# Attention of a hybrid encoder layer: the division by the row sums moved behind the values product, the sums spread by TensorE, and cache keys copied by VectorE

## The chip, the cores and the metric

One Trainium2 chip, one of its cores. The metric is the device time of one execution in microseconds (us); a lower time is better. The engines are TensorE (PE, with its weight loads as PEld), VectorE (DVE), ScalarE (ACT), GpSimd (POOL) and the DMA queues, each of which runs its own instructions in order and waits on semaphores for the others. PSUM is the memory that PE writes its products to.

## What is computed

The reference is one step of a layer with two token mixers, attention over a band of chunks and a gated delta rule, followed by an MLP. The change touches the attention alone:

```
# prompt: 1024 frames, 8 heads of 64; chunks of 64; each reads its chunk and the 8 before
sc = einsum('blhd,bmhd->bhlm', qc, kb) * scale + bias      # bias by clipped distance
sc = where(valid, sc, -inf)
p  = softmax(sc, axis=-1)
out = einsum('bhlm,bmhd->blhd', p, vb)
# sample: 8 streams of 16 frames, each reads its 512 cached keys and its own 16
p  = softmax(einsum('blhd,bmhd->bhlm', q, concat(cache_k, k)) * scale + bias)
out = einsum('bhlm,bmhd->blhd', p, concat(cache_v, v))
```

All of it is in 32-bit floats.

## The kernel before

The program is a row of stages with a barrier between them: norm and transposes of the input, the input projection, attention (`stage_attention`), the delta rule, and a tail with output projections and the MLP. The attention stage begins by turning values, keys and the bias (to about 634 us), and then runs a loop of steps over softmax rows, which this document is about.

A *block* is nine steps: the eight heads (positions 0 to 7) of 128 prompt frames, and the *stream* (position 8), 128 rows made of the eight heads of one stream's 16 frames. There are 8 blocks (0 to 7), 72 units. A head of block b reads min(b + 1, 5) tiles of 128 keys, a stream five. Heads come in pairs, one in each half of the array's rows.

For a unit u the work goes through these operations:

- *scores* (PE, L908 for a pair of heads, L919 and L922 for a stream) into one of two PSUM tiles `S`;
- the *reduction* (DVE, L815; L823 and L828 for a stream): bias added, the result written to a ring of five tiles `s`, the row maximum to `nmax`;
- the *exponential* (ACT, L780), in place, with the row sums collected in `rsum`;
- reciprocal and *scaling* (DVE, L836 and L839, function `recip`): the probabilities are multiplied by one over their row's sum;
- the *transpose* (PE, L931, `turn`) into the single PSUM tile `TR`, and its *eviction* (ACT, L753, `turned`) into a ring of four tiles `p_t`;
- *values* (PE, L957 for a pair, L971 for a stream) into the single PSUM tile `O`, and the copy of `O` (DVE, L845 and L849, function `out`).

Beside them the cached keys of the coming stream are turned: PE transposes 128 columns of them (L945) into the single PSUM tile `TK`, and ACT copies that to `a_k_cache_t` (L767). The stream's result, which stands with frames on the wrong axis, is turned through `TK` too (PE L940, ACT L760 and L761).

The order is written out: each engine walks the same list of steps `st`. At step st PE issues the scores of unit st (a pair's at its even position), the transpose of unit st - 3, the values of unit st - 5 (a pair's at its odd position), and then a transpose for the side jobs: cache keys at positions 3 to 6, the stream's result at position 7. So the values of a block's heads 4 and 5 fall in step 1 of the next block, of heads 6 and 7 in step 3, of the stream in step 4, and of heads 0 to 3 of the block itself in steps 6 and 8. DVE issues at step st the reductions, the copies of q for a stream (L863, position 7), then the copy of `O` for unit st - 6, then reciprocal and scaling for unit st - 1. ACT issues the eviction for unit st - 3, the copies of the side jobs, then the exponential of unit st. `O`, `TR` and `TK` are one tile each: PE writes them again only when they have been read (semaphores `av_read`, `tr_read`, `tk_read`). In steps 0, 2 and 4 the copy of `O` stands behind two reductions, since DVE's list has them first.

Of the kernel before, what the change touches and what calls it, by code (L numbers as in the profile page):

```python
# [14 lines left out]
ALU = mybir.AluOpType  # L15
# [5 lines left out]
P = 128  # L21
# [40 lines left out]
def sems(env, tag, *names):  # L62

    made = [env.nc.alloc_semaphore(name=f"{tag}_{n}") for n in names]
    env.sems += made
    return made
# [485 lines left out]
def stage_attention(env):  # L552
# [15 lines left out]
    far_made, = sems(env, "a", "far_made")  # L568
    ext_made, pre_made, pre_a, pre_d, bias_made, saved = sems(
        env, "a", "ext_made", "pre_made", "pre_read_act", "pre_read_dve", "bias_made", "saved")  # L570
    s_made, s_read, s_part, p_made, p_scaled = sems(
        env, "a", "s_made", "s_read", "s_part", "p_made", "p_scaled")
    tr_made, tr_read, av_made, av_read, r_made, qd_made, tk_made, tk_read = sems(
        env, "a", "tr_made", "tr_read", "av_made", "av_read", "r_made", "qd_made", "tk_made", "tk_read")
    with ExitStack() as c:
        def sb(name, shape):
            return c.enter_context(nc.sbuf_tensor("a_" + name, shape, F32))
# [22 lines left out]
        s = [sb(f"s{i}", [P, KEYS]) if i < 3 else nc.alloc_sbuf_tensor_at(  # L600
            f"a_s{i}", [P, KEYS], F32, offset=late + 4 * KEYS * (i - 3)) for i in range(SR)]
        assert late + 8 * KEYS <= env.c_at + 16 * T
        nmax, rsum, rinv = sb("nmax", [P, SR]), sb("rsum", [P, SR]), sb("rinv", [P, SR])
        part = sb("part", [P, 1])
        pt = [sb(f"p_t{i}", [P, KEYS]) if i < 2 else nc.alloc_sbuf_tensor_at(
            f"a_p_t{i}", [P, KEYS], F32, offset=env.ob_at + 4 * KEYS * (i - 2)) for i in range(4)]
# [134 lines left out]
        @block.scalar  # L741
        def _(act):
            for n in range(0, NPRE, 2):
                pre_read(act, n, lambda d, x: act.activation(d, x, ACT.Copy), pre_a)

            def turned(u):
                n = keys_of(u)[2] * P if prompt(u) else KEYS
                act.wait_ge(tr_made, u + 1)
                if u == 2:
                    act.wait_ge(saved, 16 * 6)  # L750
                if u >= 4:
                    act.wait_ge(av_made, group(u - 4) + 1)
                act.activation(pt[u % 4][:, 0:n], TR[:, 0:n], ACT.Copy).then_inc(tr_read, 1)  # L753

            def side_out(j):
                kind, x = j
                act.wait_ge(tk_made, side[j] + 1)
                if kind == "X":
                    stood = TK[:, 0:P].rearrange("p (j w q) -> p j w q", w=2, q=TS)
                    act.activation(env.oa[0:64, :, TP + TS * x:TP + TS * (x + 1)], stood[0:64, :, 0, :], ACT.Copy)  # L760
                    act.activation(env.oa[64:P, :, TP + TS * x:TP + TS * (x + 1)], stood[64:P, :, 1, :], ACT.Copy  # L761
                                   ).then_inc(tk_read, 1)
                else:
                    b, pair = divmod(x, 4)
                    if b >= 2:
                        act.wait_ge(s_made, stream(b - 2) + 1)
                    act.activation(kt[b % 2][:, pair, :], TK[:, :], ACT.Copy).then_inc(tk_read, 1)  # L767

            for st in range(STEPS):
                if 0 <= st - 3 < NU:  # L770
                    turned(st - 3)
                for j in side_jobs(st):
                    side_out(j)
                if st < NU:
                    n = keys_of(st)[2] * P if prompt(st) else KEYS
                    act.wait_ge(s_read, st + 1)
                    if st >= SR:
                        act.wait_ge(r_made, st - SR + 1)
                    x = s[st % SR][:, 0:n]
                    act.activation(x, x, ACT.Exp, scale=-1.0, bias=nmax[:, st % SR:st % SR + 1],  # L780
                                   accum_out=rsum[:, st % SR:st % SR + 1]).then_inc(p_made, 1)

        @block.vector
        def _(dve):
# [43 lines left out]
                    dve.tensor_tensor_reduce(x[:, REACH:KEYS], ps[:, REACH:KEYS], bias_own[:, P - TS - TS * b:2 * P - TS - TS * b], -SC, part[:, 0:1],  # L828
                                             ALU.add, ALU.min, least).then_inc(s_read, 1)

            def recip(u):
                r = u % SR
                dve.wait_ge(p_made, u + 1)
                if u >= SR:
                    dve.wait_ge(p_scaled, u - SR + 1)
                dve.reciprocal(rinv[:, r:r + 1], rsum[:, r:r + 1]).then_inc(r_made, 1)  # L836
                dve.wait_ge(r_made, u + 1)
                x = s[r][:, 0:keys_of(u)[2] * P if prompt(u) else KEYS]
                dve.tensor_scalar(x, x, rinv[:, r:r + 1], None, ALU.mult).then_inc(p_scaled, 1)  # L839

            def out(u):
                dve.wait_ge(av_made, group(u) + 1)
                if prompt(u):
                    b, h = divmod(u, STEP)
                    dve.tensor_copy(env.oa[:, h // 2, b * P:(b + 1) * P], O[:, 0:P]).then_inc(av_read, 1)  # L845
                else:
                    if u >= STEP:
                        dve.wait_ge(tk_made, side["X", u // STEP - 1] + 1)
                    dve.tensor_copy(so[:, :], O[:, 0:P]).then_inc(av_read, 1)  # L849

            for st in range(STEPS):
                if st < NU and (st % STEP % 2 == 0 or not prompt(st)):
                    soft(st)
                    if prompt(st):
                        soft(st + 1)
                if st + 1 < NU and not prompt(st + 1):
                    b = (st + 1) // STEP
                    if n_qd == 2:
                        dve.wait_ge(qd_made, 2)
                    if b >= 2:  # L860
                        dve.wait_ge(s_made, stream(b - 2) + 1)
                    for half in range(2):
                        dve.tensor_copy(qd[b % 2][64 * half:64 * half + 64, :, TS * half:TS * half + TS],  # L863
                                        q[64 * half:64 * half + 64, :, TP + TS * b:TP + TS * (b + 1)]
                                        ).then_inc(qd_made, 1)
                    n_qd += 2
                u = st - 6
                if 0 <= u < NU and (u % STEP % 2 or not prompt(u)):
                    out(u)
                u = st - 1  # L870
                if 0 <= u < NU:
                    recip(u)

        @block.tensor
        def _(pe):
# [50 lines left out]
            def turn(u):  # L926
                if u:
                    pe.wait_ge(tr_read, u)
                pe.wait_ge(p_scaled, u + 1)
                for i in range(keys_of(u)[2] if prompt(u) else 5):  # L930
                    last = pe.transpose(TR[:, i * P:(i + 1) * P], s[u % SR][:, i * P:(i + 1) * P], env.ident[:, :])  # L931
                last.then_inc(tr_made, 1)
# [16 lines left out]
            def values_pair(u):  # L949
# [5 lines left out]
                for i in range(n):  # L955
                    for w in range(2):
                        last = pe.matmul(O[AD * w:AD * w + AD, 0:P],  # L957
                                         vt[:, k0 // P + i, (h + w) * AD:(h + w + 1) * AD],
                                         pt[(u + w) % 4][:, i * P:(i + 1) * P], start=i == 0, stop=i == n - 1)
                last.then_inc(av_made, 1)  # L960

            def values_stream(u):
# [1542 lines left out]
```

## Time and profile before

| what | value |
|---|---|
| median of 3 runs (lowest, highest) | 2085.84 us (2085.04, 2090.85) |
| the profiled execution | 2090.87 us, span 2089.2 us |
| PE busy | 1956.8 us (94%) |
| PEld busy | 1763.6 us (84%) |
| DVE busy | 735.5 us (35%) |
| ACT busy | 633.4 us (30%) |
| POOL busy | 603.0 us (29%) |
| attention loop | from 634 to 832 us of the span |

Busy time is the sum of the lengths of an engine's instructions; the lengths of neighbours can overlap by some hundredths. The page cuts the span in 40 slices of 52 us; PE is at nine tenths or more in the input projection and in the tail, and between five and nine where attention and the delta rule run. The attention loop is a tenth of the span. In its first block PE and the others stand still from 642 to 658 us for the DMA queue that stores keys and values.

### The profile page before, as it was taken

The page shows a single profiled execution, that of the slowest core. Times are in us where ns is not written, and L with a number is a line of the kernel's source. Part 1 is how long each engine was busy: PE and PEld are TensorE (multiplying, and loading weights), DVE is VectorE, ACT ScalarE, POOL GpSimd, SP SyncE. Part 2 cuts the span into 40 slices and gives each one's busy share as a digit, 9 for nine tenths or more (in the row PEclk, how much of TensorE's full clock was granted, in tenths as well). Part 3 has the DMA queues.
Part 4 walks back from the last instruction along what each step waited for, and adds up shares of the span by engine and source line. Part 5 has one row for each costly group of instructions (what it writes and reads, how often), then busy time and mean ns, then how long its engine had stood idle before and what let it go on. Part 6 is the DMA issues. An engine that isn't in the chain of part 4 may idle for free. (4 is left out here: it accounts for less than half of the span.)

```text
span 2089.2 us, 34075 instructions
## 1 busy us (share of the span) xinstructions
PE 1956.8 (94%) x13954; PEld 1763.6 (84%) x13954; DVE 735.5 (35%) x1467; ACT 633.4 (30%) x1239; POOL 603.0 (29%) x466
## 2 busy tenths in 40 slices
PE   4999999999995888798979999999999999999998
PEld 3899999999993566577779878999999999999996
DVE  3111577211113665365564246222222222222225
ACT  5110123110003665344354235322222222222222
POOL 8012111121110000445244333333332333333333
PEclk7999999999996999799999999999999999999999
DMA  4222222622216321231044422211111111111123
GB/s 117 61 88 94 82 88 85 232 97 88 93 53 199 122 82 32 72 103 43 28 132 147 135 71 91 61 41 49 51 43 41 41 41 51 41 41 41 41 69 154
DMA packets 159271, 169.18 MB, mean 81 GB/s; under 512 B 14187, under 2 KB 130043, under 8 KB 159150
## 3 DMA queue, kind: packets, MB, share of 16 engines
q1 hardware_dynamic: 152814, 141.52, 22.2%
q10 hardware_dynamic: 6336, 25.96, 3.1%
q8 instruction: 87, 1.43, 0.3%
q14 instruction: 34, 0.28, 0.0%
HBM read 126.84 MB, written 40.55 MB: 80 GB/s over the span
## 5 line engine op out<-in xcount | busy, mean ns | idle before, releaser
L2271 DVE TENSOR_TENSOR t_acc<-t_acc,t_B 128x512 f32<-128x512 f32 x252 | 173.3, 688 | 540.8 <-PE t_B L2364 540.8
L116 PE MATMUL i_ps<-x_hi,i_w_lo 128*128 128x384 f32 x1056 | 353.4, 335 | 0.0
L116 PE MATMUL i_ps<-x_lo,i_w_hi 128*128 128x384 f32 x1056 | 353.3, 335 | 0.0
L116 PE MATMUL i_ps<-x_hi,i_w_hi 128*128 128x384 f32 x1056 | 353.2, 334 | 0.0
L2351 PE MATMUL t_B<-t_merged_hi,t_wm_lo 128*128 128x384 f32 x768 | 257.0, 335 | 1.0 <-POOL t_wm_lo L1976 1.0
L2351 PE MATMUL t_B<-t_merged_hi,t_wm_hi 128*128 128x384 f32 x768 | 256.6, 334 | 0.0
L2351 PE MATMUL t_B<-t_merged_lo,t_wm_hi 128*128 128x384 f32 x768 | 256.6, 334 | 0.0
L106 POOL TENSOR_TENSOR i_w_lo<-i_w_raw,i_w_hi 128x1024 fp32r<-128x1024 f32 x44 | 104.9, 2385 | 443.1 <-ACT i_w_hi L101 443.1
L1976 POOL TENSOR_TENSOR t_wm_lo<-t_raw,t_wm_hi 128x1024 fp32r<-128x1024 f32 x49 | 118.7, 2422 | 296.1 <-ACT t_wm_hi L2051 296.1
L116 PEld LDWEIGHTS i_ps<-x_hi,i_w_lo 128*128 128x128 f32 x1056 | 198.7, 188 | 0.0
L116 PEld LDWEIGHTS i_ps<-x_lo,i_w_hi 128*128 128x128 f32 x1056 | 198.7, 188 | 0.0
L116 PEld LDWEIGHTS i_ps<-x_hi,i_w_hi 128*128 128x128 f32 x1056 | 198.7, 188 | 0.0
L2010 POOL TENSOR_TENSOR t_f_lo<-t_f,t_f_hi 128x384 fp32r<-128x384 f32 x96 | 97.3, 1014 | 212.7 <-ACT t_f_hi L2150 212.7
L462 DVE COPY i_out<-i_ps 128x384 f32<-128x384 f32 x84 | 46.8, 558 | 300.0 <-PE i_ps L116 300.0
L101 ACT ACTIVATE i_w_hi<-i_w_raw 128x1024 fp32r<-128x1024 f32 x44 | 46.6, 1062 | 347.1 <-PE i_ps L116 347.0
L2051 ACT ACTIVATE t_wm_hi<-t_raw 128x1024 fp32r<-128x1024 f32 x49 | 51.4, 1051 | 316.6 <-PE t_B L2364 314.6
L2351 PEld LDWEIGHTS t_B<-t_merged_hi,t_wm_lo 128*128 128x128 f32 x768 | 144.2, 188 | 1.8 <-POOL t_wm_lo L1976 1.3
L2351 PEld LDWEIGHTS t_B<-t_merged_lo,t_wm_hi 128*128 128x128 f32 x768 | 144.2, 188 | 0.6
L2351 PEld LDWEIGHTS t_B<-t_merged_hi,t_wm_hi 128*128 128x128 f32 x768 | 144.1, 188 | 0.0
L2364 PE MATMUL t_B<-t_wm_hi,t_f_lo 128*128 128x512 f32 x306 | 121.2, 396 | 0.0
L2364 PE MATMUL t_B<-t_wm_hi,t_f_hi 128*128 128x512 f32 x306 | 120.1, 393 | 0.0
L2364 PE MATMUL t_B<-t_wm_lo,t_f_hi 128*128 128x512 f32 x306 | 120.0, 392 | 0.0
(321 smaller groups left out, 3405.6 us busy)
## 6 DMA issues: line engine op xcount, KB each, us to landing
proj<-i_out ACTq DMA_DIRECT2D x44, 576.0 KB, 2.8
i_w_raw<-in_w_in SPq DMA_DIRECT2D x44, 512.0 KB, 3.8
t_raw<-in_w_up SPq DMA_DIRECT2D x32, 512.0 KB, 4.4
t_raw<-in_w_down SPq DMA_DIRECT2D x32, 512.0 KB, 3.6
t_gates<-proj SPq DMA_DIRECT2D x48, 192.0 KB, 2.6
a_k_cache<-in_cache_attn_k SPq DMA_DIRECT2D x8, 1024.0 KB, 5.4
a_v_cache<-in_cache_attn_v SPq DMA_DIRECT2D x8, 1024.0 KB, 5.2
d_c<-proj SPq DMA_DIRECT2D x3, 1536.0 KB, 7.2
```

The source lines that it names most:

```text
L101: act.activation(w.hi[s][:, :, :], w.raw[s][:, :, :], ACT.Copy).then_inc(w.hi_made, 1)
L106: pool.tensor_tensor(w.lo[s][:, :, :], w.raw[s][:, :, :], w.hi[s][:, :, :].bitcast(F32), ALU.subtract).then_inc(w.lo_made, 1)
L116: last = pe.matmul(out, a[s][:, c, :], b[:, c, tokens], start=k == 0, stop=k == n - 1)
L462: dve.tensor_copy(st[s][:, g * TG:(g + 1) * TG], ps[3 * s + g][:, 0:TG]).then_inc(free, 1)
L1976: pool.tensor_tensor(flat(lo), flat(raw[n % 2]), flat(h).bitcast(F32), ALU.subtract).then_inc(lo_made, 1)
L2010: pool.tensor_tensor(f_lo[j % 2][a][:, group(g)], f[e % 2][:, :], f_hi[j % 2][a][:, group(g)].bitcast(F32), ALU.subtract).then_inc(f_lo_ma ...
L2051: act.activation(flat(made_in(key)[0]), flat(raw[n % 2]), ACT.Copy).then_inc(hi_made, 1)
L2271: dve.tensor_tensor(a, a, B[(ND * j + d) % 4][:, :], ALU.add).then_inc(added, 1)
L2351: last = pe.matmul(B[5 + e % 3][:, 0:TG], p_[:, cc, :], q_[:, cc, group(g)], start=n == 0, stop=n == 3 * DC - 1)
L2364: done = pe.matmul(B[(ND * min(i, NP_ - 2) + d) % 4][:, :], p_[:, tile(t)], q_[:, cols], start=first and n == 0, stop=last and n == 5)
```

## The change

The probabilities are no longer scaled. `recip` is gone; PE transposes the exponentials as they are, and ACT's exponential waits for the result that used its slot of `rsum`, which is now a ring of eight. Behind the values of a pair PE adds two matmuls (L955 of the changed kernel): the weights are a head's column of row sums, repeated over 64 columns, the moving operand is the identity, so that columns 128 to 255 of `O` hold, in the rows of each head, the sum of every frame. DVE's `out` then takes the reciprocal of that 128 x 128 piece into `rinv` and multiplies the result by it on the way out of `O`. For a stream the rows of `O` are the rows of the softmax, so there one column of reciprocals is taken from `rsum` and used as a scalar. The copies out of `TK` move from ACT's list to DVE's (function `side_out`), at the end of each step.

```diff
-        nmax, rsum, rinv = sb("nmax", [P, SR]), sb("rsum", [P, SR]), sb("rinv", [P, SR])
+        nmax, rsum, rinv = sb("nmax", [P, SR]), sb("rsum", [P, NR_]), sb("rinv", [P, P])
...
-                for j in side_jobs(st):
-                    side_out(j)
                 if st < NU:
                     n = keys_of(st)[2] * P if prompt(st) else KEYS
                     act.wait_ge(s_read, st + 1)
-                    if st >= SR:
-                        act.wait_ge(r_made, st - SR + 1)
+                    if st >= NR_:
+                        act.wait_ge(av_read, group(st - NR_) + 1)
...
-            def recip(u):
...
-                dve.reciprocal(rinv[:, r:r + 1], rsum[:, r:r + 1]).then_inc(r_made, 1)
-                dve.wait_ge(r_made, u + 1)
-                x = s[r][:, 0:keys_of(u)[2] * P if prompt(u) else KEYS]
-                dve.tensor_scalar(x, x, rinv[:, r:r + 1], None, ALU.mult).then_inc(p_scaled, 1)
-
             def out(u):
                 dve.wait_ge(av_made, group(u) + 1)
+                g = group(u)
+                if g:
+                    dve.wait_ge(av_read, g)
                 if prompt(u):
                     b, h = divmod(u, STEP)
-                    dve.tensor_copy(env.oa[:, h // 2, b * P:(b + 1) * P], O[:, 0:P]).then_inc(av_read, 1)
+                    dve.reciprocal(rinv[:, :], O[:, P:2 * P]).then_inc(r_made, 1)
+                    dve.wait_ge(r_made, g + 1)
+                    dve.tensor_tensor(env.oa[:, h // 2, b * P:(b + 1) * P], O[:, 0:P], rinv[:, :], ALU.mult).then_inc(av_read, 1)
                 else:
+                    dve.wait_ge(p_made, u + 1)
+                    dve.reciprocal(rinv[:, 0:1], rsum[:, u % NR_:u % NR_ + 1]).then_inc(r_made, 1)
+                    dve.wait_ge(r_made, g + 1)
                     if u >= STEP:
                         dve.wait_ge(tk_made, side["X", u // STEP - 1] + 1)
-                    dve.tensor_copy(so[:, :], O[:, 0:P]).then_inc(av_read, 1)
+                    dve.tensor_scalar(so[:, :], O[:, 0:P], rinv[:, 0:1], None, ALU.mult).then_inc(av_read, 1)
+
+            def side_out(j):
...
+                    dve.tensor_copy(kt[b % 2][:, pair, :], TK[:, :]).then_inc(tk_read, 1)
...
-                u = st - 1
-                if 0 <= u < NU:
-                    recip(u)
+                for j in side_jobs(st):
+                    side_out(j)
...
-                pe.wait_ge(p_scaled, u + 1)
+                pe.wait_ge(p_made, u + 1)
...
+                for w in range(2):
+                    last = pe.matmul(O[AD * w:AD * w + AD, P:2 * P], rsum[:, (u + w) % NR_:(u + w) % NR_ + 1].to_broadcast([P, AD]),
+                                     env.ident[:, :], start=True, stop=True)
                 last.then_inc(av_made, 1)
```

DVE in steps 4 and 5 of a block with five key tiles, before, from the second reduction on (`a_TK` and `a_O` are the PSUM tiles, in brackets the semaphores waited for; L845 copies heads 6 and 7, L849 the stream):

```order
L815 ISA a_s4_1608,a_nmax<-a_S1,a_bias 128x640 [waits a_p_made,a_far_made,a_tr_made,a_s_made]
L815 ISA a_nmax 128x1
L845 COPY oa_ob<-a_O 128x128 [waits a_av_made]
L836 RECIPROCAL a_rinv<-a_rsum 128x1 [waits a_p_scaled,a_p_made]
L839 TENSOR_SCALAR a_s2<-a_s2,a_rinv 128x640 [waits a_r_made]
L849 COPY a_stream_out_1606<-a_O 128x128 [waits a_tk_made,a_av_made]
L836 RECIPROCAL a_rinv<-a_rsum 128x1 [waits a_p_scaled,a_p_made]
L839 TENSOR_SCALAR a_s3_1607<-a_s3_1607,a_rinv 128x640 [waits a_r_made]
```

The same stretch in the changed kernel (L822 and L824 read `O` for the pair, L827 and L831 for the stream, L844 copies cache keys):

```order
L799 ISA a_s4_1608,a_nmax<-a_S1,a_bias 128x640 [waits a_p_made,a_far_made,a_tr_made,a_s_made]
L799 ISA a_nmax 128x1
L822 RECIPROCAL a_rinv<-a_O 128x128 [waits a_av_read,a_av_made]
L824 TENSOR_TENSOR oa_ob<-a_O,a_rinv 128x128 [waits a_r_made]
L844 COPY a_k_cache_t0<-a_TK 128x512 [waits a_s_made,a_tk_made]
L827 RECIPROCAL a_rinv<-a_rsum 128x1 [waits a_p_made,a_av_read,a_av_made]
L831 TENSOR_SCALAR a_stream_out_1606<-a_O,a_rinv 128x128 [waits a_tk_made,a_r_made]
L844 COPY a_k_cache_t0<-a_TK 128x512 [waits a_s_made,a_tk_made]
```

The reading of `O` has become two operations of 128 x 128, both scalings have left, and two key copies stand between and behind.

PE from the scores of the first stream to the next block, before (L919 and L922 scores of the stream, L957 values of heads 2 and 3, L908 scores of the next pair):

```order
L919 MATMUL a_S<-a_k_cache_t,a_q_diag 32x512 x4
L922 MATMUL a_S<-k,a_q_diag 32x128 x4
L931 MATMUL a_TR<-ident,a_s 128x128
L957 MATMUL a_O<-a_p_t_1609,a_v_tok 64x128
L957 MATMUL a_O<-a_p_t_1610,a_v_tok 64x128
L908 MATMUL a_S<-k,q 128x256 x2
```

And in the changed kernel, from the same scores on:

```order
L913 MATMUL a_S<-a_k_cache_t,a_q_diag 32x512 x4
L916 MATMUL a_S<-k,a_q_diag 32x128 x4
L925 MATMUL a_TR<-ident,a_s 128x128
L951 MATMUL a_O<-a_p_t_1609,a_v_tok 64x128
L951 MATMUL a_O<-a_p_t_1610,a_v_tok 64x128
L955 MATMUL a_O<-ident,a_rsum 64x128 x2
L902 MATMUL a_S<-k,q 128x256 x2
```

Two matmuls have come between the values and the next scores; the rest keeps its order.

## Rows read from the trace of the kernel before

**Rows 1.** Busy time by stretch (us, instructions), granted clock in parts of full speed.

```profile
core 0: us, PE busy (x) PEld busy (x) DVE busy (x) ACT busy (x) POOL busy (x), PEclk, DMA share, GB/s
660.00:684.00 24.00, 20.84 (x138) 11.37 (x140) 10.30 (x49) 11.43 (x36) 0.00 (x0) 0.59 0.27 90
762.00:788.00 26.00, 21.70 (x240) 15.41 (x244) 16.12 (x52) 16.80 (x34) 0.00 (x0) 1.00 0.25 83
```

**Rows 2.** Timeline of PE, two plain steps: start, length, [idle before].

```profile
751.08 0.77 PE L931 MATMUL a_TR<-ident,a_s 128*128 128x128 f32 x5
752.64 0.77 PE L931 MATMUL a_TR<-ident,a_s 128*128 128x128 f32 x5 [0.79 <-ACT a_p_t L753]
753.34 1.31 PE L957 MATMUL a_O<-a_p_t,a_v_tok 128*64 128x128 f32 x20
754.58 1.35 PE L908 MATMUL a_S<-k,q 64*128 64x512 f32 x8
```

**Rows 3.** Timeline of ACT, the eviction between two transposes.

```profile
751.88 0.70 ACT L753 ACTIVATE a_p_t<-a_TR 128x640 f32<-128x640 f32 x1 [1.33 <-PE a_TR L931]
```

**Rows 4.** Timeline of DVE, the same two steps.

```profile
751.18 0.82 DVE L815 CUSTOM_DVE_ANT_0 a_s<-a_S,a_bias 128x640 f32<-128x640 f32 x1 [1.38 <-PE a_S L908]
...
752.68 0.28 DVE L845 COPY oa_ob<-a_O 128x128 f32<-128x128 f32 x1
752.88 0.15 DVE L836 RECIPROCAL a_rinv<-a_rsum 128x1 f32<-128x1 f32 x1
753.07 0.55 DVE L839 TENSOR_SCALAR a_s<-a_s,a_rinv 128x640 f32<-128x640 f32 x1
```

**Rows 5.** Timelines of DVE and PE, step 4 of block 4.

```profile
738.28 0.28 DVE L845 COPY oa_ob<-a_O 128x128 f32<-128x128 f32 x1
...
738.67 1.08 PE L971 MATMUL a_O<-a_v_cache,a_p_t 128*32 128x128 f32 x32 [1.22 <-ACT a_p_t L753]
```

**Rows 6.** Timelines of ACT, PE and DVE, steps 4 to 7 of block 4.

```profile
740.59 0.60 ACT L767 ACTIVATE a_k_cache_t<-a_TK 128x512 f32<-128x512 f32 x1 [2.40 <-PE a_TK L945]
...
741.24 0.66 PE L945 MATMUL a_TK<-ident,a_k_cache 128*128 128x128 f32 x4
...
745.37 0.40 DVE L863 COPY a_q_diag<-q 64x64 f32<-64x64 f32 x2
```

**Rows 7.** DVE by line and shape: count, busy us, mean ns, idle before.

```profile
L836 DVE RECIPROCAL a_rinv<-a_rsum 128x1 f32<-128x1 f32 x72 | 11.4, 158 | 40.0 <-ACT a_s L780 39.8
...
L1506 DVE TENSOR_TENSOR d_dd<-d_dd,d_B 128x128 f32<-128x128 f32 x18 | 4.7, 287 | 3.0 <-PE d_B L1663 2.5
...
L739 DVE COPY a_k_out<-a_S 128x512 f32<-128x512 f32 x3 | 2.1, 692 | 0.5 <-PE a_S L887 0.5
...
L1464 DVE RECIPROCAL d_vec<-d_vec 128x8 f32<-128x8 f32 x4 | 0.8, 203 | 0.1
...
L1464 DVE RECIPROCAL d_vec<-d_vec 128x4 f32<-128x4 f32 x1 | 0.2, 179 | 0.0
```

**Rows 8.** DVE and PE, block 4 step 1, block 2 step 3.

```profile
728.80 0.29 DVE L845 COPY oa_ob<-a_O 128x128 f32<-128x128 f32 x1
...
729.24 1.09 PE L957 MATMUL a_O<-a_p_t,a_v_tok 128*64 128x128 f32 x16
...
690.84 0.28 DVE L845 COPY oa_ob<-a_O 128x128 f32<-128x128 f32 x1
...
691.81 0.66 PE L957 MATMUL a_O<-a_p_t,a_v_tok 128*64 128x128 f32 x8
```

**Rows 9.** Timeline of PE, values with two key tiles, what follows.

```profile
681.31 0.66 PE L957 MATMUL a_O<-a_p_t,a_v_tok 128*64 128x128 f32 x8
681.90 0.66 PE L945 MATMUL a_TK<-ident,a_k_cache 128*128 128x128 f32 x4
```

**Rows 10.** PE and one stretch of the stage after attention.

```profile
966.85 0.63 PE L1745 MATMUL d_B<-ident,d_o 128*128 128x128 f32 x4 [1.28 <-DVE d_o L1565]
968.45 1.07 PE L1606 MATMUL d_B<-d_sq,pick 128*32 128x256 f32 x16 [0.97 <-DVE oa_ob L1573]
...
964.00:970.00 6.00, 3.75 (x92) 2.82 (x88) 3.87 (x9) 1.02 (x4) 1.62 (x1) 1.00 0.02 4
```

More of the change, by code:

```diff
@@ L570, in stage_attention @@
         env, "a", "ext_made", "pre_made", "pre_read_act", "pre_read_dve", "bias_made", "saved")
-    s_made, s_read, s_part, p_made, p_scaled = sems(
-        env, "a", "s_made", "s_read", "s_part", "p_made", "p_scaled")
+    s_made, s_read, s_part, p_made = sems(env, "a", "s_made", "s_read", "s_part", "p_made")
     tr_made, tr_read, av_made, av_read, r_made, qd_made, tk_made, tk_read = sems(
         env, "a", "tr_made", "tr_read", "av_made", "av_read", "r_made", "qd_made", "tk_made", "tk_read")
+    NR_ = 8
     with ExitStack() as c:
@@ L753, in turned @@
                 act.activation(pt[u % 4][:, 0:n], TR[:, 0:n], ACT.Copy).then_inc(tr_read, 1)
[L755 to L767, printed above, removed]
             for st in range(STEPS):
@@ L776, in _ @@
                     act.wait_ge(s_read, st + 1)
-                    if st >= SR:
-                        act.wait_ge(r_made, st - SR + 1)
+                    if st >= NR_:
+                        act.wait_ge(av_read, group(st - NR_) + 1)
                     x = s[st % SR][:, 0:n]
                     act.activation(x, x, ACT.Exp, scale=-1.0, bias=nmax[:, st % SR:st % SR + 1],
-                                   accum_out=rsum[:, st % SR:st % SR + 1]).then_inc(p_made, 1)
+                                   accum_out=rsum[:, st % NR_:st % NR_ + 1]).then_inc(p_made, 1)
         @block.vector
@@ L829, in soft @@
                                              ALU.add, ALU.min, least).then_inc(s_read, 1)
-            def recip(u):
[L832 to L835, printed above, removed]
-                dve.reciprocal(rinv[:, r:r + 1], rsum[:, r:r + 1]).then_inc(r_made, 1)
-                dve.wait_ge(r_made, u + 1)
-                x = s[r][:, 0:keys_of(u)[2] * P if prompt(u) else KEYS]
-                dve.tensor_scalar(x, x, rinv[:, r:r + 1], None, ALU.mult).then_inc(p_scaled, 1)
@@ L847, in out @@
                     if u >= STEP:
                         dve.wait_ge(tk_made, side["X", u // STEP - 1] + 1)
-                    dve.tensor_copy(so[:, :], O[:, 0:P]).then_inc(av_read, 1)
+                    dve.tensor_scalar(so[:, :], O[:, 0:P], rinv[:, 0:1], None, ALU.mult).then_inc(av_read, 1)
+            def side_out(j):
+                kind, x = j
+                dve.wait_ge(tk_made, side[j] + 1)
+                if kind == "X":
+                    stood = TK[:, 0:P].rearrange("p (j w q) -> p j w q", w=2, q=TS)
+                    dve.tensor_copy(env.oa[0:64, :, TP + TS * x:TP + TS * (x + 1)], stood[0:64, :, 0, :])
+                    dve.tensor_copy(env.oa[64:P, :, TP + TS * x:TP + TS * (x + 1)], stood[64:P, :, 1, :]).then_inc(tk_read, 1)
+                else:
+                    b, pair = divmod(x, 4)
+                    if b >= 2:
+                        dve.wait_ge(s_made, stream(b - 2) + 1)
+                    dve.tensor_copy(kt[b % 2][:, pair, :], TK[:, :]).then_inc(tk_read, 1)
```

## The prediction

> **What bounds the kernel now.** I began with the busy table of the attention stage [rows 1]. In the stretch at the upper clock PE is busy 21.70 of 26.00 us, DVE and ACT some 16 each: PE sets the pace, with holes. Then I read the three engines' timelines over two plain steps [rows 2 to 4]. PE runs scores (754.58), a transpose of five tiles (.70), a hole of .79, another transpose, values (1.24), scores again: 4.78 us from one values to the next such point. The hole is the one TR tile: the transpose ends at 751.85, ACT starts to evict at 751.88 and takes .70; ACT was idle, so the hole is not ACT being late. DVE meanwhile starts the two softmax reductions when the scores are there (751.18), at 752.68 copies the previous results out of O (.28), and then takes two reciprocals and two scalings. PE's next values, at 753.34, need that copy; it ended at 752.96, and with .11 us for the signal (copy end 738.56, PE start 738.67 in [rows 5]) PE could have gone at 753.07. So the copy has .27 us to spare there, and none in step 4: the values of the stream at 738.67 start the moment the copy is read, after a hole of 1.22 us. The profile puts that hole down to ACT, which is one of the things waited for; the copy, behind two reductions, ended last of them, .11 us before PE started.
>
> **What the change removes.** Seventy-two reciprocals of one column and as many scalings (.15 and .55 us each [rows 4]) leave DVE, and PE's transposes then wait for the exponentials alone. DVE waited for PE's scores before the reductions, not the other way round (1.38 us idle for them ahead of 751.18 [rows 4]), and the transposes come three steps behind. I count this removal at nothing. ACT loses the copies of cache keys, .60 each [rows 6], and was not the bound: nothing either.
>
> **What it puts in O's way.** Releasing O takes a copy of .28 now. Afterwards it takes a reciprocal of 128x128 out of O, then a multiplication of 128x128, and PE's next values wait for both. The multiplication has a row, 287 ns [rows 7]. The reciprocal has none at this size. One column takes 158 ns, four 179, eight 203 [rows 7]: about 6 ns for each further element, against 287 ns for the whole multiplication. Lower bound: it streams like the copy, .29 us. Upper bound: the steepest pair of rows, one to four columns, 7.0 ns each, gives .158 + 127 x .007 = 1.05. I take 6 ns, since the pair of four and eight columns is the nearest to 128 that there is: .158 + 127 x .006 = .92 us. The gap from a reciprocal's end to the dependent operation is .04 (753.03 to 753.07). O is then released .92 + .04 + .29 - .29 = .96 us later than today.
>
> The Trainium skill (VectorE: DVE Perf Modes, section "First, the fixed hardware budget") says that Reciprocal is an iterative divide with a repeat count of 8; with the 0.96 GHz of its section "Specifications" an estimate is 128 x 8 / 0.96 = 1.07 us on top of the fixed part, some 1.2 us, against .92 by the rows. By that the sum below would be about 35 us in place of 28.6. The rows agree that a reciprocal's element costs several times another operation's, at three quarters of that price.
>
> Now the places where PE waits for O, a block being nine steps (eight heads and the stream):
> - Step 1 (values of heads 4 and 5 of the block before). Blocks 1 to 4 have almost no slack: in block 4 the copy ends at 729.09 and the values start at 729.24 [rows 8], .04 beyond the signal. .92 each, 3.7. Blocks 5 to 7 have .27: .69 each, 2.1.
> - Step 3 (heads 6 and 7). Block 2: copy ends 691.12, values 691.81 [rows 8], slack .57, so .39. From block 4 on it is about what the plain steps show, .25: four times .71. Block 3 between them, .55. In block 1 the stream's transposes run at the lower clock and cover it. 3.8.
> - Step 4 (the stream). No slack: 7 x .96 = 6.7.
> - The end, after the last scores: heads 6 and 7, .7, and the last stream values, .96. 1.7.
> Together 17.9 us. After the lengthened release DVE is still free before the next scores, so DVE itself does not become the bound; the wait is a chain, scores, reductions, release, values.
>
> **PE's added work.** Two matmuls for each of 32 pairs, shaped like a values matmul (128 rows, 64 columns of weights, 128 moving), which show as two records each. Values of 8 records take .59 us start to next start [rows 9], of 20 records 1.24 [rows 2]: 12 records in .65, so four in .22. They stand behind the values and before what PE does next, and the holes come elsewhere, so all of it counts: 28 x .22, and four pairs at 1.2 GHz, where I double it (.44): 7.9 us. Between nothing, if they ran beside other work, and .28 a pair, the price of two transposes (.70 for five), 10 us. That the weights are one column repeated has no row.
>
> **Keys copied by DVE.** PE's transposes of cache keys use one bank and wait for its copy. ACT's copy takes .60 and the second transpose (741.24) starts right behind it (ends 741.19) [rows 6]. DVE's copy of this shape takes .69 [rows 7]: .1 later, once at the second transpose and once behind the fourth. In step 7 the two copies of q (.40 [rows 6]), which the stream's scores wait for, now stand behind the fourth key copy: I put .13 more. DVE waits for no key transpose at a time when it has reductions ready, because PE issues the transposes ahead of the scores. The copy of the stream's turned results (step 7) stands before the stream's reduction; that delay falls beside transposes and values. .33 x 8 = 2.6, between nothing and twice. The last stream result gets a reciprocal on the path, .2.
>
> **Sum.** 17.9 + 7.9 + 2.6 + .2 = 28.6 us. The profiled execution took 2090.87 (span 2089.2), the highest of the runs shown being 2090.85 and their median 2085.84. On the profiled one that gives 2119.5, on the median 2114.4. I predict 2114.
>
> **Rivals.**
> 1. The reciprocal streams like a copy (.29): release .33 later. Step 1: 1.3, step 3: .3, step 4: 2.3, end: .4, then the 10.7 of the other terms: 15.1, so 2101. Against it: the slope of the small reciprocals, where four more columns cost 24 ns. Chance .11; in a quarter of it the added matmuls and key copies are hidden too and no change can be told.
> 2. The reciprocal is steeper (1.05 or more): release 1.09 later. Step 1: 6.7, step 3: 4.6, step 4: 7.6, end: 1.9; 20.8 + 10.7 = 31.5, so 2117 or beyond. For it: the pair of one and four columns. Chance .12. By the estimate from the Trainium skill's page above it would be 2121.
> 3. PE's clock falls. The hole in step 4 grows to 2.2 us, and 1.5 us stand in steps 1 and 3. If the grant falls to 1.2 GHz there, and comes back as late as in the first blocks (granted mean .59 from 660 to 684 [rows 1]), some 22 us of PE work a block take 18 longer, of which the holes swallow 4: 14 x 6 blocks, about 2200. Against it: in the next stage PE did .63 us of work between an idle 1.28 and an idle .97, up to 968.45, and the window around it was granted 1.00 [rows 10]. Chance .06.
> 4. ACT sets the pace after all, through the key copies ahead of its exponentials, and taking them off pays: 32 copies of .60 [rows 6], 19 us, less 7.9 for PE, 11 faster: 2075. It decides only where PE waits for an eviction longer than the transpose, signal and eviction themselves take; the .03 us between transpose and eviction [rows 2, 3] speak against it. Chance .03.
> The forecast itself has .68 and its own range, 2109 to 2117.
>
> **How the numbers follow.** About .3% (6 us) is what can be told from no change. Only rival 4 is faster, .03; within .3% is the quarter of rival 1, .03; the rest, .94, is slower. The range for 8 in 10 goes down to rival 1's 2101 and up past rival 2, with a few us for the dearer matmuls and for the clock rising a little later in block 1: 2101 to 2123. Rivals 3 and 4 and the low part of 1 are left out.
>
> **What would show it.** In the profile of the changed kernel the reciprocal from O should read near .92 us; PE's holes before the stream values near 2.2 us and before the values of steps 1 and 3 near .7, where there are none now; the values' matmuls followed by four more records of .06; the granted clock unchanged from 690 on; the stages behind attention as long as before and only starting later. The prediction is wrong if the reciprocal is under .4 or over 1.05 us, if DVE reaches the reductions late, or if the next stages change length.

## The result and the profile after

The changed kernel takes 2126.54 us (median of four runs, 2121.03 to 2131.27) against 2087.46 for the kernel before beside it: a ratio of 1.0173, 95% interval 1.0153 to 1.0193, some 36 us slower (.0173 of 2089, the median of before in the later comparisons). The quotient of the two medians here would be 1.0187; against 2089.78, the median of the 51 later runs of before, it is 1.0176, close to the ratio on record, which this text goes by. The direction was as forecast; the time lies above the predicted 2114 and above the range, which ended at 2123.

The page of the profiled execution of after (2131.27 us) begins so; TensorE is 19 us busier than before, VectorE 14:

```profile
span 2129.6 us, 34196 instructions
PE 1976.1 (93%) x14082; PEld 1780.8 (84%) x14082; DVE 749.7 (35%) x1411; ACT 614.9 (29%) x1191; POOL 603.0 (28%) x466
```

Step 1 of block 5 and step 4 of block 6, from PE's timeline of after (start, length, instruction, idle before it). They answer to [rows 2, 5]:

```profile
771.66 0.77 PE L925 MATMUL a_TR<-ident,a_s 128*128 128x128 f32 x5 [0.80 <-ACT a_p_t L753]
773.12 1.31 PE L951 MATMUL a_O<-a_p_t,a_v_tok 128*64 128x128 f32 x20 [0.69 <-DVE oa_ob L824]
774.24 0.42 PE L955 MATMUL a_O<-ident,a_rsum 128*64 128x128 f32 x4
...
810.49 0.77 PE L925 MATMUL a_TR<-ident,a_s 128*128 128x128 f32 x5
813.47 1.08 PE L968 MATMUL a_O<-a_v_cache,a_p_t 128*32 128x128 f32 x32 [2.21 <-issue]
814.34 0.50 PE L968 MATMUL a_O<-a_v_tok,a_p_t 128*32 128x128 f32 x8
814.77 1.12 PE L939 MATMUL a_TK<-ident,a_k_cache 128*128 128x128 f32 x4
```

Before the values there is now a hole of .69, and before the stream's values one of 2.21 where 1.22 stood. Behind that hole something else is new: the four key transposes take 1.12 us, where the same four took .66 [rows 6].

The release of O in DVE's timeline of after, which answers to [rows 4]:

```profile
777.46 0.95 DVE L822 RECIPROCAL a_rinv<-a_O 128x128 f32<-128x128 f32 x1
778.45 0.29 DVE L824 TENSOR_TENSOR oa_ob<-a_O,a_rinv 128x128 f32<-128x128 f32 x1
```

DVE's groups of after by line and shape (count, busy us, mean ns, idle before), which answer to [rows 7]:

```profile
L822 DVE RECIPROCAL a_rinv<-a_O 128x128 f32<-128x128 f32 x32 | 30.5, 954 | 5.2 <-PE a_O L955 5.0
L844 DVE COPY a_k_cache_t<-a_TK 128x512 f32<-128x512 f32 x32 | 22.1, 691 | 64.0 <-PE a_TK L939 64.0
```

The busy table of after by stretch (us; the granted clock is the column PEclk), first in attention, then the last 25 us of the delta stage:

```profile
core 0: us, PE busy (x) PEld busy (x) DVE busy (x) ACT busy (x) POOL busy (x), PEclk, DMA share, GB/s
706.00:742.00 36.00, 28.43 (x281) 17.76 (x279) 22.68 (x60) 17.86 (x43) 0.00 (x0) 1.00 0.31 112
742.00:747.00 5.00, 4.51 (x31) 3.08 (x32) 0.56 (x3) 1.03 (x3) 0.00 (x0) 0.66 0.01 3
756.00:760.00 4.00, 4.00 (x53) 3.48 (x44) 1.11 (x3) 0.44 (x1) 0.00 (x0) 0.57 0.24 67
814.00:818.00 4.00, 4.00 (x44) 3.28 (x37) 1.27 (x4) 1.01 (x2) 0.00 (x0) 0.57 0.43 121
...
1081.00:1106.00 25.00, 14.50 (x104) 10.85 (x102) 7.70 (x17) 7.12 (x18) 3.35 (x2) 0.50 0.14 40
```

The same table of before for its loop from 680 us on:

```profile
680.00:833.00 153.00, 130.67 (x1393) 88.28 (x1391) 90.42 (x297) 98.67 (x221) 0.76 (x2) 1.00 0.22 76
```

So TensorE was granted the full clock from 680 to 833 us before. After it falls to the lower level, half of it, for a few microseconds four times (the fourth stretch, at 702, is not shown here; the windows of .57 and .66 hold some time at the full clock too).

For the rest I use one measure that a trace gives to .02 us: a *block*, from the first scores of a block to those of the next in PE's timeline. In block 5, where neither kernel loses clock, it is 24.54 us before (749.80 to 774.34) and 28.28 after (768.82 to 797.10): 3.74 more, and the prediction's terms come to 3.57 for it (.69, .71 and .96 for the release, .88 for the matmuls, .33 for the keys). The table holds it for every kernel that ran, with the attention loop (first scores to the first product of the delta stage), the delta stage (from there to the first product of the tail) and the number of stretches at the lower clock that begin between 690 us and 10 us before the end of attention (where PE stands at the barrier). The last two rows are second traces of both kernels.

| kernel | ratio to before (95%) | attention us | block 5 us | stretches | delta stage us |
|---|---|---|---|---|---|
| before | | 199.4 | 24.54 | 0 | 230.7 |
| after | 1.0173 (1.0153 to 1.0193) | 231.5 | 28.28 | 4 | 238.6 |
| e1 copy for the reciprocal | 1.0080 (1.0051 to 1.0108) | 209.1 | 26.28 | 0 | 236.8 |
| e2 keys on ScalarE | 1.0157 (1.0130 to 1.0184) | 231.7 | 27.93 | 3 | 229.4 |
| e3 no spreading matmuls | 1.0160 (1.0135 to 1.0186) | 226.3 | 27.40 | 4 | 231.3 |
| e4 before, copy first | 0.9967 (0.9948 to 0.9987) | 189.3 | 23.25 | 0 | 236.2 |
| e5 after, release first | 1.0065 (1.0049 to 1.0082) | 210.5 | 25.77 | 0 | 230.7 |
| e6 before, keys on VectorE | 1.0033 (1.0018 to 1.0048) | 202.2 | 24.88 | 0 | 236.6 |
| e8 after, hole filled | 1.0177 (1.0142 to 1.0212) | 229.2 | 28.22 | 2 | 237.0 |
| e9 before, values between | 0.9931 (0.9909 to 0.9954) | 181.3 | 22.41 | 0 | 229.6 |
| e10 the same, copy earlier | 0.9914 (0.9896 to 0.9931) | 176.7 | 21.98 | 0 | 230.0 |
| e11 after, values between | 1.0000 (0.9987 to 1.0013) | 193.7 | 24.14 | 0 | 237.7 |
| e12 before again | 1.0003 (0.9990 to 1.0016) | 199.2 | 24.54 | 0 | 230.0 |
| e13 after again | 1.0174 (1.0152 to 1.0196) | 228.6 | 28.28 | 2 | 231.8 |

### The profile page after: what moved, and what is told of

The parts are those of the page before. It is cut to its first block and busy times, and to the rows that moved or that the text cites. A ratio compares the mean times of both kernels' runs of the same rounds, so it can differ in the third digit from the quotient of the medians.

```text
span 2129.6 us, 34196 instructions
## 1 busy us (share of the span) xinstructions
PE 1976.1 (93%) x14082; PEld 1780.8 (84%) x14082; DVE 749.7 (35%) x1411; ACT 614.9 (29%) x1191; POOL 603.0 (28%) x466
```

## The experiments

**The reciprocal (e1).**

```diff
-                    dve.reciprocal(rinv[:, :], O[:, P:2 * P]).then_inc(r_made, 1)
+                    dve.tensor_copy(rinv[:, :], O[:, P:2 * P]).then_inc(r_made, 1)
```

> The kernel after, with a copy of 128x128 in place of the reciprocal out of O (the division is left out; all waits and instructions stand as they do). The copy takes about .29 us in place of .954, so O is released some .66 us earlier. Theory A (the release of O is the loss, the clock's stretches at .6 in attention are chance): steps 1, 3, 4 and the end give back 13 to 14 us, so 2126.5 goes to about 2113, still with some four stretches of about 4 us at a granted .6. Theory B (the longer holes make the clock fall, and that is the part beyond the predicted 28.6): the holes before the stream's values shrink from 2.2 to about 1.55 us, the stretches at .6 go as well, and the time is 2101 to 2107. Theory C (the reciprocal is beside the point, TensorE's added matmuls and the key copies cost nearly all): above 2120.

The kernel of e1 leaves the division out. DVE's group of the copy:

```profile
L822 DVE COPY a_rinv<-a_O 128x128 f32<-128x128 f32 x32 | 9.2, 288 | 6.1 <-PE a_O L955 5.9
```

The copy took 288 ns, .666 less than the reciprocal, and block 5 fell by 2.00 us: three times .666, once for each of the three places where PE waits for O. PE's timeline of e1 at the stream's values:

```profile
769.42 1.08 PE L968 MATMUL a_O<-a_v_cache,a_p_t 128*32 128x128 f32 x32 [1.54 <-ACT a_p_t L753]
```

The busy table of e1 over the loop:

```profile
690.00:845.00 155.00, 128.54 (x1422) 89.98 (x1421) 78.54 (x234) 76.04 (x159) 1.07 (x2) 1.00 0.18 63
```

The hole went from 2.21 to 1.54, and with it every stretch at the lower clock: 1.00 throughout. In time 1.0080 of before is about 2106, inside what theory B named. What is left of the release here, .34 longer than before's, cost .52 of block 5's 1.74 (the rest being the .88 and the .34 below): that is all of .34 in step 4 and, in steps 1 and 3, what the slack of .25 and .27 leaves of it, as the prediction's terms would have it.

**The added matmuls (e3) and the keys (e2, e6).** In e3 these lines go, and the reciprocal takes O's values in place of the sums:

```diff
-                for w in range(2):
-                    last = pe.matmul(O[AD * w:AD * w + AD, P:2 * P], rsum[:, (u + w) % NR_:(u + w) % NR_ + 1].to_broadcast([P, AD]),
-                                     env.ident[:, :], start=True, stop=True)
```

> The kernel after, without the two matmuls per pair that spread the sums; the reciprocal is taken of O's values instead (so the result is not the quotient asked for). Theory A (the added matmuls stand on TensorE's path): 28 x .22 and 4 x .44, about 8 us less: 2118 to 2119. Rival (they run in the hole that the wait for O leaves, and what comes behind them waits anyway): under 2 us less, 2125 or more. If TensorE's granted clock follows its holes, the stretches at .6 in attention stay as they are, since the holes do.

Block 5 fell by .88, four times .22: the price in the prediction, all of it on the path. The stretches stayed, four, each behind a hole of 1.9 to 2.2 us. In time (1.0160 against 1.0173) only some 3 of the forecast 8 us showed (6 by the medians), and the intervals overlap; block 1 of e3 had 15.7 us at the lower clock where after had 7.6.

In e2 `side_out` goes back to ScalarE's list, in e6 the kernel before gets it on VectorE. These are the two places of the call in e6; the first stands in ScalarE's list ahead of the exponential, the second last in VectorE's step, and the function moves with them. e2's diff is the reverse:

```diff
-                for j in side_jobs(st):
-                    side_out(j)
...
+                for j in side_jobs(st):
+                    side_out(j)
```

> The kernel after, with the copies of turned cache keys and of the turned stream result back on ScalarE. The measure is the length of block 5 (first scores to first scores of the next block), 28.28 us in the kernel after at full clock. Theory A (the prediction's term of .33 a block): 27.95, some 2.6 us less in all, about 2124. Theory A2 (the holes of .24 at two places a block behind VectorE's key copies all count): 27.7 or less, 4 us or more in all. Rival (ScalarE's exponentials stand behind the copies and take the gain): 28.28 or more. The release holes of 2.2 us stay, so if these make the clock fall, there are again some four stretches of 3.4 us at the lower clock in attention.

> The kernel before, with only the copies of turned cache keys and of the turned stream result moved to VectorE (its last work in each step). Theory A: block 5 goes from 24.54 to about 24.9, .33 a block and 2.6 us in all, about 2091. Theory A2: .5 to .6 a block, 4 to 5 us. Rival (VectorE is fuller here by its scalings of .55 than in the kernel after, so that the copies come later still): 1 us a block or more, 8 us and more. No theory expects the clock to fall in the blocks from 690 us on.

Block 5 fell by .35 in e2 and grew by .34 in e6: theory A in both. In time e2 (1.0157 against 1.0173) can't be told from after. e6 is 1.0033 (1.0018 to 1.0048), some 7 us, more than the 2.8 by which its attention grew. Its delta stage was in its longer form, which comes below.

**The order on VectorE (e4, e5).** The same move in the kernel before and in the kernel after:

```diff
             for st in range(STEPS):
+                u = st - 6
+                if 0 <= u < NU and (u % STEP % 2 or not prompt(u)):
+                    out(u)
                 if st < NU and (st % STEP % 2 == 0 or not prompt(st)):
                     soft(st)
...
-                u = st - 6
-                if 0 <= u < NU and (u % STEP % 2 or not prompt(u)):
-                    out(u)
```

> The kernel before, with one move in VectorE's step: the copy out of O stands ahead of the two softmax reductions and not behind them. Theory A (TensorE's hole of 1.22 us before the stream's values is the copy standing behind two reductions): the hole closes to what the transpose and its eviction leave, some 1.1 us in each of 7 blocks and a little in step 1: 6 to 9 us less than before, 2078 to 2081. Rival (the hole is ScalarE's eviction, as the profile's attribution has it, or the reductions start later by the .3 of the copy and the transposes wait for that): within 2 us of before.

> The kernel after, with the release of O (reciprocal, multiplication) ahead of the two softmax reductions in VectorE's step. The release of some 1.3 us then runs beside TensorE's scores of 1.28 us. Theory A (the loss is the order: release behind reductions): the 17.9 us of release waits go, and the hole of 1.22 us that the stream's values had before as well (some 8 us); left are the matmuls (7.9) and the key copies (2.6): 2126.5 less 18 to 26 is 2100 to 2108, and 6 us less where the clock no longer falls: 2092 to 2102. Theory B (clock): no stretch at .6 left in attention. Rival (VectorE becomes the bound, the reductions start .95 us later in each step, and the exponentials, transposes and next scores with them): no gain or slower, 2120 to 2150.

PE's timeline of e4 at the stream's values:

```profile
756.01 0.77 PE L931 MATMUL a_TR<-ident,a_s 128*128 128x128 f32 x5
756.71 1.08 PE L971 MATMUL a_O<-a_v_cache,a_p_t 128*32 128x128 f32 x32
```

PE's timeline of e5 at the same place, and at the stream's scores:

```profile
768.40 0.76 PE L925 MATMUL a_TR<-ident,a_s 128*128 128x128 f32 x5
769.21 1.08 PE L968 MATMUL a_O<-a_v_cache,a_p_t 128*32 128x128 f32 x32
...
778.94 1.06 PE L913 MATMUL a_S<-a_k_cache_t,a_q_diag 128*32 128x512 f32 x8 [1.27 <-DVE a_q_diag L861]
```

In e4 the hole of 1.22 is closed; block 5 falls by 1.29. It was the copy behind the reductions, not the eviction that the row of before names [rows 5]. Attention is 10.1 us shorter, the time some 7 (.9967), with a delta stage in its longer form. In e5 the hole of 2.21 is closed too, no stretch at the lower clock is left after 690 us (one begins at 685, in block 1, 1.2 us behind a hole of 1.27), and block 5 falls by 2.51 in spite of a new hole: in step 7 the release now stands ahead of the two copies of q, and the stream's scores wait 1.27 us for them. The release still lasts as long, but the only wait for it that is left is this new one: against e4, the kernel before with the same order, block 5 is 2.52 longer, where .88 of matmuls, .34 of key copies and 1.27 of this wait come to 2.49. The new wait was not foreseen, and the time, 2103, lies just above the 2092 to 2102 that theory A gave with the clock's part.

**Is it the holes that bring the clock down? (e8)**

```diff
+                b = u // STEP
+                if b + 1 < NB:
+                    pe.wait_ge(tk_read, side["K", 4 * (b + 1)] + 1)
+                    for i in range(10):
+                        pe.transpose(TK[:, i % 4 * P:(i % 4 + 1) * P], env.ident[:, :], env.ident[:, :])
                 pe.wait_ge(av_read, group(u))
-                b = u // STEP
```

> The kernel after, with ten more transposes of the identity (1.4 us, into the bank of the key transposes, not read) issued ahead of the stream's values, where TensorE waits 2.2 us for O; the release itself is as long as before. Theory B (long holes make the granted clock fall): the idle there shrinks to .8 us, the stretches of the lower clock that began behind those holes go, blocks 4 and 6 take 27.6 and 28.3 in place of 30.64 and 29.40, and the kernel becomes 3 to 6 us faster although TensorE does more: 2121 to 2124. Theory A (the stretches are chance and have nothing to do with the holes): three to five stretches of 3.4 us again, the same 2126. Rival (the transposes do not fit in the hole): block 5 longer than 28.28 and a slower kernel.

PE's timeline of e8 at step 1 of block 4, then at the filled hole of a later block:

```profile
740.37 0.66 PE L925 MATMUL a_TR<-ident,a_s 128*128 128x128 f32 x4 [0.69 <-ACT a_p_t L753]
742.04 1.79 PE L951 MATMUL a_O<-a_p_t,a_v_tok 128*64 128x128 f32 x16 [1.02 <-DVE oa_ob L824]
...
781.16 1.25 PE L965 MATMUL a_TK<-ident 128*128 128x128 f32 x10
783.48 1.08 PE L972 MATMUL a_O<-a_v_cache,a_p_t 128*32 128x128 f32 x32 [1.07 <-DVE oa_ob L824]
```

The busy table of e8 behind that step 1:

```profile
742.30:745.70 3.40, 3.40 (x24) 2.41 (x22) 0.00 (x0) 0.61 (x2) 0.00 (x0) 0.50 0.00 0
```

The filler fits: block 5 is 28.22. No stretch begins behind the stream's hole any more. Two are left, in blocks 3 and 4, both behind the pair of holes in step 1 (.58 and 1.08, .69 and 1.02), where one of after's four began as well. Over after, its repeat, e2 and e3 there are 13 such stretches: eleven begin just behind the hole of 1.9 to 2.2 us before the stream's values, two behind that pair. These four traces have 24 such long holes, so not every long hole brings the clock down. In the nine traces whose holes there stay under 1.6 us (before and its repeat, e1, e4, e5, e6 and e9 to e11) there is none from 690 us on. The gain of 3 to 6 us did not show: 1.0177 against 1.0173, with intervals of .4% and .7%, and an attention of 229.2 us, between the 228.6 and 231.5 of the two traces of after. That the holes bring the clock down is what the places and the three kernels without the long hole (e1, e5, e8) show; which hole does it and which doesn't stays open. The size, some 1.2 us for each stretch, is read from blocks (block 6: 29.40 and 29.44 with one, 28.28 next to it without; block 4: 30.64 with two, 27.85 without), not from the runs' times. What would happen with the holes of step 1 filled too wasn't tried.

**A better order, for both kernels (e9 to e11).** These start from the order of e4 and e5. PE's values of a pair move one step ahead, so that in steps 0 and 2 they stand between two transposes; from e10 on the release moves with them:

```diff
-                    elif u % STEP % 2:
-                        values_pair(u - 1)
+                u = st - 4
+                if 0 <= u < NU and prompt(u) and u % STEP % 2:
+                    values_pair(u - 1)
```

> The kernel before with the copy out of O ahead of the reductions (as in the run that gave .9967), and TensorE's values of a pair one step earlier, so that in steps 0 and 2 of a block they stand between the two transposes, where TensorE waits .79 us for the eviction. Theory A (those two holes are the evictions and nothing else): block 5 goes from 23.25 to about 21.7, some 11 us less than that run, about 2072 to 2075. Rival (the copy out of O or the reductions come late instead): block 5 at 23 or more, 2080 to 2085.

> The kernel before with the values of a pair between the two transposes (as in the run with block 5 of 22.41 us), and now also the copy out of O one step earlier, so that it stands ahead of step 6's reductions and the values of step 7 do not wait for it. Theory A: the wait of .36 before those values goes, block 5 about 22.05, some 3 us less: 2070 to 2072. Rival (the copy now waits for values and holds up the reductions of step 6): 22.4 or more, 2074 or more.

> The kernel after, with the same two moves: values of a pair between the two transposes on TensorE, the release of O (reciprocal and multiplication as they are, .954 and .291) one step earlier and ahead of the reductions on VectorE. Theory A (the release costs only where it stands between TensorE and its next values; the change's other two costs stay): block 5 is that of the kernel before with these moves and .88 for the added matmuls and .34 for the key copies, 23.2 to 23.5, no stretch of the lower clock from 690 us on, 2078 to 2088. Rival 1 (VectorE has no room for a release of 1.3 us anywhere): 24.5 or more, 2095 and more. Rival 2 (the longer release still makes the clock fall): stretches at the lower clock behind holes of 1 us and more.

PE's timeline of e10 in step 2, without the eviction's hole:

```profile
741.50 0.77 PE L934 MATMUL a_TR<-ident,a_s 128*128 128x128 f32 x5
742.19 1.31 PE L960 MATMUL a_O<-a_p_t,a_v_tok 128*64 128x128 f32 x20
743.44 0.77 PE L934 MATMUL a_TR<-ident,a_s 128*128 128x128 f32 x5
```

PE's timeline of e11 at the two places where it still waits:

```profile
759.17 1.31 PE L954 MATMUL a_O<-a_p_t,a_v_tok 128*64 128x128 f32 x20 [0.79 <-ACT a_p_t L753]
...
769.41 1.35 PE L905 MATMUL a_S<-k,q 64*128 64x512 f32 x8 [0.96 <-DVE a_nmax L812]
```

e9 gained less in block 5 than the two holes of .79 (.84 in place of 1.6), since other waits came up (.52 for the stream's reductions, .36 for an eviction, .36 for O); e10 took the last of them away. At .9914 (.9896 to .9931) it is the fastest here, 18 us below the kernel before. e11, the change with the same order, is as fast as the kernel before (1.0000, .9987 to 1.0013), and no stretch of the lower clock is left. Against e10 its block 5 is 2.16 longer where after's was 3.74: .88 of matmuls, .79 before the values of step 5 (the row names the eviction, but e10 goes on at that place without a hole; VectorE copies a key tile before it releases the stream's result, and that release, from 758.67 and .35 long, ends .15 before PE starts), and .96 in place of .52 behind the stream's scores. Theory A's 23.2 to 23.5 was .6 too low, rival 1's 24.5 not reached. So of the release of 128x128 some .44 us a block is left on the path: VectorE does it from 767.07 to 768.35, just ahead of the stream's reductions.

**The two kernels once more (e12, e13).** Neither kernel is changed.

> The kernel before once more, for a second trace. If the length of the delta stage (some 230 or some 237 us, with 28 to 33 or 45 to 58 us at the lower clock) is a matter of the execution, it is either here, with the same blocks in attention (24.54); if it belonged to the kernel it would be 230.7 again and the first scores again at 634.2.

> The kernel after once more, for a second trace. If the delta stage's 238.6 us belonged to the change, it is about 238 again; if it is a matter of the execution, it is either some 230 or some 237. If the release holes make the clock fall, there are again two to five stretches of 3.4 us at the lower clock in attention from 690 us on, each behind the hole before the stream's values or the pair of holes in step 1, in other blocks than before or the same. Blocks without such a stretch take 28.28. Median 2121 to 2130.

Blocks without a stretch are the same to .02 us. The delta stage, in which no kernel differs, is not: 229.4 to 231.8 us in eight traces and 236.2 to 238.6 in six, and it does not go by kernel: after had 238.6, its repeat 231.8, and e4 and e6, both kernels of before's family, 236.2 and 236.6. The busy table of e13, after again, for the last 25 us before the tail:

```profile
1071.00:1096.00 25.00, 12.65 (x188) 9.54 (x188) 11.26 (x26) 8.38 (x25) 3.35 (x2) 0.90 0.15 40
```

The same of e6, of before's family:

```profile
1048.00:1073.00 25.00, 14.56 (x104) 10.91 (x104) 7.89 (x19) 6.75 (x18) 3.35 (x2) 0.51 0.14 38
```

So e6's long stage is granted .51 there (.50 in after's row above), the short one of e13 .90; two of the long ones, of e1 and e8, have .71. Over the whole stage the six long ones spend 45 to 58 us at the lower clock, the eight short ones 28 to 34. So a long delta stage is no property of the changed kernel: its own repeat has a short one, and kernels without the change have long ones.

## Why the prediction missed

Steps that held:
- *The release of O.* The reciprocal takes .954 us, not .92, and O comes free 1.0 later. Holes of 2.2, .69 and .69 were forecast as 2.2, .7 and .7. In block 5 it costs 2.52 (3.74 less .88 and .34) where the terms give 2.36. Per element it is (954 - 154) / 127 = 6.3 ns, taking the 154 ns of one column in this kernel. The Trainium skill (VectorE: DVE Perf Modes, section "First, the fixed hardware budget") says a repeat count of 8, from which the estimate was 1.2 us; the measurement decides, and it is a fifth below that.
- *The added matmuls*, .88 a block as forecast, and *the keys*, .34 or .35 for .33. That the removed scalings and copies give nothing back agrees with e1, whose block adds up without them.

Over the whole loop these terms were 28.6. The loop of the traces grew by 32.1 and, from repeat to repeat, 29.4; with the stretches taken off by their blocks (5.3 for four, 2.4 for two, from e8's block 2 of 22.27 and the pairs of blocks above) it is about 27 both times. Block 1, which starts with the clock still low, is short by more than this gap: it grew by 1.12 only, where the terms give some 3.5, and had 7.6 us at the lower clock in place of 15.0.

Steps that failed:
- *"the granted clock unchanged from 690 on"*, and with it rival 3's price. The rival was set up as all or nothing: the clock falls in every block and stays away as long as in the cold first blocks, 2200 us, .06. The chip did something smaller: in some blocks, behind the long holes, it fell for a few microseconds and came back while PE was busy. That is 2.4 to 5.3 us, which a forecast with 2.2 us holes in six blocks should have carried as a term of its own. The one row held against it, a hole of 1.28 in the next stage [rows 10], was shorter than the 1.9 to 2.2 in question. The same trace has a hole of that size where attention ends, and there the clock, at 1.00 up to 833 us, falls; the prediction did not use it (PE's timeline and the busy table of before):

```profile
833.60 0.59 PE L1583 MATMUL d_B<-g,cum 128*128 128x4 f32 x2 [2.13 <-DVE d_gm L1443]
...
834.00:836.00 2.00, 2.00 (x10) 2.00 (x11) 0.00 (x0) 0.00 (x0) 1.67 (x2) 0.50 0.97 324
```

  The Trainium skill (TensorE: Matmul & The Clock Gate, section "What's actually happening") says that the array runs throttled by default and that recent activity releases it; the rows agree, in that each stretch follows a hole.
- *"the stages behind attention as long as before"*. The delta stage was 7.9 us longer in the trace that was compared, and its repeat shows that the change does not bring this about each time. The two pairs of traces differ by 40.4 (2129.6 less 2089.2) and by 31.5 (2119.5 less 2088.0) in their spans; the runs' ratios give 36. About 29 to 32 us of this are in attention. The rest, 4 to 7 us, goes with the granted clock. The mean clock of each run stands beside its time: at the same mean clock, from .966 to .970, after's runs are 30 to 33 us above those of before. But after's eight runs have a median of .9665 (.962 to .970), before's 51 one of .970 (.966 to .975), and from .970 to .966 the time of before grows from 2090.6 to 2095.5. Only traced runs show in which stage the clock was lost. A greater share of long delta stages after the change would fit (four of eight traces of its family, two of six of before's), but is not shown, and what would bring it about stays open.
- *The base.* 2085.84 was the median of three runs; medians of eight to nineteen later ones are 2089 to 2090. The same sum on 2089 is 2118, and with the 2.4 to 5.3 us of the stretches 2120 to 2123.
- *The range* ended at 2123 because the only upward rival that it took in was a dearer reciprocal, with a few us for the matmuls and for the clock in block 1. It had no width for stages that the change doesn't touch, though the three runs of before themselves lay 6 us apart.

## What to carry to other kernels

When results are normalised after the product and not before, the division moves from an engine's spare time into the release of the accumulator: find the instruction behind which the next product waits, and put the release ahead of work that can wait. Here the order of both engines' lists was worth 18 us to the kernel before and 36 to the changed one, and the change itself cost 36 us in the old order and 18 in the new. Before a change that lengthens a hole of the matrix engine, look in the trace for the longest hole that kept the full clock; a hole beyond it is a cost of unknown size, and the range has to hold it.

## What the runs showed of the hardware

- A reciprocal of 128x128 out of PSUM takes 954 ns on VectorE where a copy of the same piece takes 288.
- TensorE can lose its full clock in the middle of a stage in which it is busy about four fifths of the time (after: 28.43 of 36), behind one idle of 1.9 to 2.2 us, and four transposes then take 1.12 us in place of .66. Eleven of 24 such idles did it. From 690 us on a single idle of up to 1.54 us (e1) never did in these traces; the pair in step 1, .58 and 1.08 or .69 and 1.02, did four times of ten, and at 685 us in e5 the clock fell behind idles of .57 and 1.27.
- One stage of the same code can last 230 us, with 28 to 34 of them at the lower clock, or 237, with 45 to 58, and kernels with and without the change, and the same kernel in two executions, had both.
